# Moving tiles in a weight ring: the first feed-forward tile ahead of two modulation tiles, and three other loads moved

### What is the reference?

```python
for l in range(DEPTH):                        # DEPTH = 2, D_MODEL = 1024, D_FF = 2816
    mod = silu(cond) @ w_mod[l] + b_mod[l]    # 1024 x 6144, in the order sh1, sc1, g1, sh2, sc2, g2
    h = x * (1 + sc1) + sh1
    q, k, v, xb, xc = split(h @ w_in)         # queries, keys, values, LRU input, GLU input
    attn = attend(q, k, v, cache_k, cache_v)  # latent tokens also see cached keys and values
    lru  = bi_rglru(dwconv(xb))               # block weights lru_wa, lru_wx
    conv = conformer_conv(xc)
    y = sum_b(sigmoid(h @ w_merge)_b * (branch_b @ w_branch_b)) @ w_out
    x = layer_norm(ALPHA * x + g1 * y)
    u = dwconv3((x * (1 + sc2) + sh2) @ ffn_w_up)
    g, v = split(u)
    x = layer_norm(ALPHA * x + g2 * ((gelu(g) * v) @ ffn_w_down))
```

### What was edited?

In the list of tiles, `up` tile 0 moves ahead of `mod` tiles 10 and 11. On GpSimd, the load of layer 0's LRU weights moves from before attention to after the call for `mod` tile 5; the load of layer 1's query weights moves from the end of the feed-forward to gate product 16 of 22; the loads of layer 1's cached keys and values move behind the call for `dn` tile 4. TensorE's program is not edited.

```diff
@@ weight_tiles
         names += [(("out", l, j), 8, 512) for j in range(2)]
+        names += [(("up", l, 0), 8, 512)]
         names += [(("mod", l, j), 8, 512) for j in range(ATT_MOD, 12)]
-        names += [(("up", l, j), 8, 512) for j in range(11)]
+        names += [(("up", l, j), 8, 512) for j in range(1, 11)]
@@ pool_program
         for l in range(DEPTH):
             if l > 0:
                 pool.wait_ge(grp, ("fin", l - 1))
-            pool.dma_start(lruw[:], lruw_d[l]).then_inc(ld["lruw"], l)
-            if l > 0:
+                pool.dma_start(lruw[:], lruw_d[l]).then_inc(ld["lruw"], l)
                 pool.wait_ge(h_ok, (l, 0, 7, 1))
                 pool_layer_start(pool, l)
...
             for j in range(4, ATT_MOD):
                 pool_use(pool, ("mod", l, j))
+                if l == 0 and j == 5:
+                    pool.dma_start(lruw[:], lruw_d[l]).then_inc(ld["lruw"], l)
             pool_lru(pool, l)
...
             for c in range(NFF):
                 if c % 2 == 0:
                     pool_use(pool, ("up", l, c // 2))
+                if c == 16 and l + 1 < DEPTH:
+                    pool_queries(pool, l + 1)
...
             if l + 1 < DEPTH:
-                pool_context(pool, l + 1)
-                pool_queries(pool, l + 1)
                 for j in range(4):
                     pool_use(pool, ("mod", l + 1, j))
             pool_use(pool, ("dn", l, 4))
+            if l + 1 < DEPTH:
+                pool_context(pool, l + 1)
             pool_proj_ln(pool, l, "2", "dn", (("dn", l, 5), ("dn", l, 6), ("dn", l, 7)))
```

### What does the profiler show before the change?

One profiled execution on the slowest core, in us unless ns is written; L12 is line 12 of the kernel. 1 busy time (PEld: TensorE's weight loads), 2 busy tenths in 40 slices (PEclk: granted clock), 3 DMA queues, 4 the chain that ended last, 5 costly groups with the idle time before them and its releaser, 6 DMA issues.

```text
span 1225.7 us, 19888 instructions; the slowest of 8 cores (1210.1 to 1225.7 us)
## 1 busy us (share of the span) xinstructions
PE 1114.7 (91%) x7106; PEld 527.4 (43%) x7106; DVE 731.8 (60%) x1170; ACT 640.2 (52%) x722; POOL 251.1 (20%) x266
## 2 busy tenths in 40 slices
PE   0489989999997999997999998999999799999994
PEld 0246534444443444443444653444444344444441
DVE  0345465668558888761357646566755787787154
ACT  1148787854246664541236878775324655545133
POOL 4310011000022333351124001100003133333110
PEclk9999999999998999998999999999999888999998
DMA  9999426345947456549064981533593735552112
GB/s 139 220 170 158 88 60 116 67 89 91 198 91 115 81 108 112 93 73 163 2 112 80 204 179 45 116 78 78 106 200 73 130 70 93 96 109 48 24 44 94
DMA packets 56672, 129.08 MB, mean 105 GB/s; under 512 B 7488, under 2 KB 35712, under 8 KB 52608
## 3 DMA queue, kind: packets, MB, share of 16 engines
q0 software_dynamic: 40896, 98.97, 49.1%
q1 hardware_dynamic: 15680, 28.84, 7.7%
HBM read 202.69 MB, written 10.52 MB: 174 GB/s over the span
## 4 chain that ended last, share of the span: by engine, by line
PE 76%; DMA 9%; DVE 6%; issue 4%; ACT 3%; POOL 1%; SPq 1%; POOLq 0%; ACTq 0%; DVEq 0%
PE ps L153 70%; PE ps L156 6%; DMA sb_wsl<-w_mod 5%; DMA sb_wsl<-wts 4%; ACT sb_arena L162 2%; DVE sb_arena L165 2%; DVE sb_xT L165 1%; DVE sb_arena L171 1%; SPq L189 1%; ACT L162 1%; POOL sb_arena L165 1%; DVE sb_xT L171 0%; DMA sb_upad<-sb_confT 0%; PE ps L159 0%; DVE sb_arena L180 0%
## 5 line engine op out<-in xcount | busy, mean ns | idle before, releaser
L153 PE MATMUL ps<-sb_hT,sb_wsl 128*128 128x512 bf16 x2624 | 603.3, 388 | 26.9 <-DMA sb_wsl<-wts 17.8
L153 PEld LDWEIGHTS ps<-sb_hT,sb_wsl 128*128 128x128 bf16 x2624 | 259.5, 99 | 354.5 <-issue 82.9
L171 DVE SCALAR_TENSOR_TENSOR sb_arena<-ps,sb_vecs,sb_arena 128x1020 f32<-128x1020 f32 x176 | 220.6, 1273 | 58.9 <-ACT sb_arena L162 58.8
L162 ACT ACTIVATE sb_arena<-ps,sb_vecs 128x1024 f32<-128x1024 f32 x104 | 123.6, 1189 | 160.2 <-PE ps L153 78.8
L162 ACT ACTIVATE sb_arena<-ps 128x1024 bf16<-128x1024 f32 (+3 forms) x152 | 132.3, 911 | 62.5 <-PE ps L153 37.9
L171 DVE SCALAR_TENSOR_TENSOR sb_xT<-ps,sb_der,sb_xT 128x512 f32<-128x512 f32 x64 | 47.7, 749 | 139.2 <-PE ps L153 139.0
L162 ACT ACTIVATE sb_arena<-ps,sb_hbm 128x512 f32<-128x512 f32 x96 | 65.4, 687 | 111.3 <-PE ps L153 80.1
L162 ACT ACTIVATE sb_arena<-sb_xT 128x512 bf16<-128x512 f32 x64 | 40.3, 630 | 148.2 <-DVE sb_xT L171 131.9
L189 POOL DMA_DIRECT2D sb_wsl<-wts x67 | 37.4, 558 | 356.6 <-PE ps L153 311.7
L165 DVE TENSOR_TENSOR sb_xT<-sb_xT,sb_arena 128x512 f32<-128x512 f32 x160 | 106.4, 719 | 3.7 <-DVE sb_arena L171 0.5
L162 ACT ACTIVATE sb_arena<-sb_arena 128x1024 bf16<-128x1024 f32 (+2 forms) x88 | 84.4, 972 | 12.3 <-DVE sb_arena L168 6.3
(11 more groups left out here) (120 smaller groups left out, 1190.3 us busy)
## 6 DMA issues: line engine op xcount, KB each, us to landing
sb_wsl<-wts POOLq DMA_DIRECT2D x31, 1024.0 KB, 10.1
sb_wsl<-w_mod POOLq DMA_DIRECT2D x24, 1024.0 KB, 15.9
sb_wsl<-wts POOLq DMA_DIRECT2D x26, 768.0 KB, 9.6
sb_upad<-sb_confT SPq DMA_DIRECT2D x128, 71.3 KB, 2.5
sb_arena<-wts POOLq DMA_DIRECT2D x8, 704.0 KB, 13.0
sb_wsl<-wts POOLq DMA_DIRECT2D x8, 704.0 KB, 11.0
sb_xT<-x POOLq DMA_DIRECT2D x8, 512.0 KB, 34.4
sb_xT<-x SPq DMA_DIRECT2D x8, 512.0 KB, 13.1
```

The source lines that it names most:

```text
L153: return Ins(self.e and self.e.matmul(out, lhsT, rhs, start=start, stop=stop))
L162: return Ins(self.e and self.e.activation(out=out, in_=in_, func=func, **kw))
L171: return Ins(self.e and self.e.scalar_tensor_tensor(out=out, in0=in0, scalar=scalar, in1=in1, op0=op0, op1=op1))
```

### How fast was the old version?

| | before |
|---|---|
| median of 3 runs (lowest, highest) | 1232.33 us (1230.99, 1289.72) |
| profiled execution | 1227.27 us |
| span of its slowest core (core 0) | 1225.7 us |
| spans of its cores | 1210.1 to 1225.7 us |
| TensorE (PE) busy | 1114.7 us, 91% |
| VectorE (DVE), ScalarE (ACT), GpSimd (POOL) busy | 60%, 52%, 20% |
| chain that ended last: PE, DMA, DVE | 76%, 9%, 6% |
| PE waiting for `mod` tiles (`sb_wsl<-w_mod`) | 42.7 us |
| PE waiting for other ring tiles (`sb_wsl<-wts`) | 17.8 us |

### Faster or slower?

The edit cost 1.6% of the run time.

The changed kernel took 1249.9 us (median of 1249.48, 1249.90 and 1252.70) against 1230.99 us (median of 1230.63, 1230.99 and 1232.33): ratio of the means 1.0157, 95% interval 1.0132 to 1.0183. These numbers leave out executions in which one die ran at a lower clock than the other; on the chip of the first four experiments one die was about 1% behind in nearly every execution, of the kernel before too, so those four have ratios of medians without an interval, and the slowest core of its other die puts their kernels in the same order (1223 us before; 1214, 1253, 1225 and 1232 us in the order of the experiments).

The account below looks back on a forecast made before the run. TensorE was taken to bound the feed-forward stage. Losses of 6 and 9 us in each of two layers, minus 5 us of gains, made 25, less some for layer 1's clock: 1255 us, range 1242 to 1267.

Parts of the forecast that it names:

- the first wait: Feed-forward start: TensorE waits for late modulation tile 11, with matmuls, sums and norm after it; 6 us per layer.
- the second: Early feed-forward: TensorE stalls for the third feed-forward tile, issued only after the second gate product; 7 us per layer.
- the clock's rise after it: Feed-forward, after the third tile's stall: TensorE's clock must rise again; 2 us per layer.
- The late place: Feed-forward start: GpSimd's issue after two additions goes to modulation tile 11, landing in 10.7 us; 6 us per layer.
- The ring slides: Feed-forward: look-ahead from the first tile reaches only the second, tiles 3 to 5 wait; nine us per layer with restart.
- What follows the stall: Feed-forward, behind the third tile's stall: 2 us more per layer for the clock to rise again.
- less some: Layer 1: its already throttled clock gives back part of the forecast loss of 25 us; no size given.
- The sum: Whole kernel: 2 x (6 + 9) - 5 = 25 us lost, less some for layer 1's throttled clock.
- The clock after a wait: Feed-forward, after the third tile's stall: matmuls start slowly until the clock rises; 2 us per layer.
- The layer boundary: Between layers: fourth modulation tile's wait starts some 3 us earlier, but context loads precede the needed pair; about 2 us gained.
- The start: Wait at 74.08 us: layer 0's LRU weights no longer stand ahead in the queue; about 3 us gained.

Follow-up runs that it names:

- the first four experiments: Changed kernel with old ring order: 0.997; kernel before with new ring order: 1.023; changed kernel with third feed-forward tile issued earlier: 1.005, with modulation tile 11 earlier: 1.012.

### Why was the prediction right, and where its terms missed?

The main cause, shown: the new order of the ring makes TensorE wait at two places in each layer, for modulation tile 11 and for the third feed-forward tile. With the old order put back and the other moves kept, the kernel took 0.997 of the time before; with the new order alone 1.023 on the same chip. On another chip the new order with the two tiles issued earlier took 0.990, where the whole change measured 1.018.

The mechanism was as predicted. The sizes were not: per layer the prediction added 6 us for the first wait, 7 for the second and 2 for the clock's rise after it. The first term was too large and the last too small.

- **The late place passes to another tile that TensorE needs just as early.** The prediction said that GpSimd's issue behind a late pair sum, which had gone to the first feed-forward tile, is kept for modulation tile 11, which TensorE multiplies ahead of that tile. The trace shows it: issue at 373.14 us in layer 0, a landing of 10.04 us in layer 0 and 8.38 us in layer 1, waits of 7.61 and 5.95 us, where the kernel before waited 3.03 and 3.95 us for the first feed-forward tile. The landing had been put at 10.7 us, and the term of 6 us per layer was too large: from that issue to the end of the first two tiles the slowest core took 46.0 us (373.14 to 419.15) against 41.7 us (374.45 to 416.19), 4.3 more, and in layer 1 42.7 against 42.4 us, 0.3 more. With tile 11 alone issued 9 us earlier the waits for it were gone and the feed-forwards took 175.4 and 174.9 us, against 179.7 and 180.7 with the new order alone on the same chip.
- **The ring slides, and the third feed-forward tile comes late.** The prediction put a stall of 7 us on it. Measured on the slowest core: waits of 8.17 us in layer 0 and 8.51 us in layer 1. With the third tile issued when TensorE was done with the first, both waits were gone, the feed-forwards took 171.8 and 170.8 us on that same chip, and the kernel measured 1.005. This was the larger of the two.
- **What follows the stall was mis-sized.** On the slowest core the rest of layer 0's feed-forward took 129.6 us after the stall (427.32 to 556.93) against 124.3 us (416.19 to 540.51), 5.3 us more and not 2; layer 1's took 130.1 against 129.7 us, since that core of the kernel before ran there at a lower clock already (granted 0.89 over 1000 to 1040 us, where layer 0 had 1.00 over 410 to 440 us). So that core lost 17.7 us in layer 0 and 9.2 us in layer 1, where the prediction had 15 in each and "less some" for the clock. It is not the core to read the sum from alone. On the six cores whose traces hold all 704 matmuls of either feed-forward, the medians say: from tile 10 to the end of the first two tiles 4.4 and 2.4 us more (forecast 6), stalls of 7.2 and 7.5 us (forecast 7), after the stall 4.5 us more in both layers (forecast 2).
- **The sum.** Over the eight cores the median losses were 15.8 and 14.9 us, so the sum of 30 held; a term that was too large and one that was too small made up for each other, which is luck.
- **The clock after a wait.** The windows of the changed kernel on its slowest core (window, length, TensorE's busy time and count, ..., granted clock, DMA share, GB/s):

```profile
427.30:440.00 12.70, 12.68 (x47) 5.24 (x48) 4.41 (x8) 4.21 (x4) 0.65 (x1) 0.78 1.01 161
440.00:480.00 40.00, 40.00 (x179) 17.80 (x178) 29.42 (x43) 23.90 (x22) 14.28 (x10) 0.95 0.60 111
```

  After 8.17 us without a matmul TensorE does 47 in 12.70 us, 0.27 us each, at a mean granted clock of 0.78 (its weight loads come 0.43 us apart at first, twice the later 0.22: the lower of its two levels, 1.2 GHz, then the upper, 2.4 GHz). Against 0.22 us each at full clock this restart costs about 2.3 us beyond the stall (47 x 0.05), near the 2 that were forecast. The Trainium skill, "TensorE: Matmul & The Clock Gate", Part 1, says that the idle array falls to half clock and that activity releases it; the trace agrees. The restart is not the whole: the granted clock falls again while TensorE works without a gap (0.83 over 438.3 to 444.9 us, 0.91 over 465 to 475 and over 520 to 530 us), where the kernel before had 1.00 from 410 to 540 us. In the 129.6 us after the stall 59 matmuls stand 0.26 us apart, about 0.05 us more each than at full clock, which is the other 3 us of the 5.3.
- **The layer boundary.** Forecast: the wait for the fourth modulation tile goes, the context loads then delay the pair sum, about 2 us remain. Measured: 5.11 us of waiting for the tile went, 5.08 us of waiting for the pair sum came in place of 2.06, and the boundary took 28.25 us against 31.15 us on the slowest core, 2.9 us less; over the eight cores it was 1.9 us less.
- **The start.** About 3 us were forecast from taking layer 0's LRU weights out of the queue. TensorE's wait for the first modulation tile inside attention fell from 2.29 to 0.39 us and that work began 2.9 us earlier (85.61 against 88.47 us); on the slowest core 1.3 us of it were left at the first feed-forward, because the last depthwise convolution waited 2.51 us for its input rows instead of 0.53. This step missed on that core. Over the eight cores the gain was 4.4 us. The prediction read the 14.26 and 16.02 us that the late transfers take on the chain as waits; TensorE itself waited 2.29 us at the start and 5.11 us at the boundary.

The time came out 5 us under the 1255 us that were forecast. On the slowest core the feed-forwards lost 27 us and not 30, and the rest of the kernel gave back 4.7 us where 5 were forecast for the moved loads (1.3 ahead of the first feed-forward, 2.9 at the boundary, 0.5 ahead of the second feed-forward), which is the 22.2 us between the profiled spans. The moved loads alone, with the old order put back, were worth 3.3 us (1233.45 against 1236.7 us). The medians of the runs lie 18.9 us apart, as the execution profiled before was itself 3.7 us under its median (1227.27 against 1230.99 us).

### What carries over to other kernels?

In a ring that is filled in list order, moving one tile ahead does not remove a late issue, it hands it to the next tile and shortens the look-ahead behind it; list for each issue point which tile it reaches before and after, and set that beside the order in which the consumer reads. What counts is where the issue stands in the issuing engine's own program: two issues per layer, moved a few instructions earlier, turned 1.018 of the time before into 0.990. When loads are moved off one wait, look at what the issuing engine does next for the bottleneck engine.

### What did the runs show that was not expected?

The clock falls again after the restart, with no wait in between. In the changed kernel six of the eight cores in layer 0 and all eight in layer 1 ran about 40 to 80 of the matmuls behind the third tile's stall 0.26 us apart, where 0.22 is the full clock. In the kernel before only two cores did so, in layer 1 alone (115 matmuls), and with both tiles issued early no core did; there the 576 matmuls behind the first two tiles took 124.3 us in both layers. What lowers the clock in these stretches was not tried.

The two waits add up, though the ratios seem to say more. On one chip the third tile issued early took 7.9 and 9.9 us off the two feed-forwards, set against the new order alone, and tile 11 issued early 4.3 and 5.8 us, together 12.2 and 15.7; both edits took 15.3 and 15.7 us off those of the whole change on another chip. The ratios of the single edits (1.005 and 1.012) must not be set beside the 1.016 of the first chip: on their own chip the new order alone measured 1.023 and the moved loads alone 0.997, from which an estimate of the whole change there is 1.020.

Transfers issued together land in turn. The three tiles and the `dn` tile that GpSimd issued at 417.03 to 419.2 us in the changed kernel, in its DMA view over 410 to 440 us (count, KB, median us to landing):

```profile
sb_wsl<-wts POOLq DMA_DIRECT2D x3, 1024.0 KB, 16.4
sb_arena<-wts POOLq DMA_DIRECT2D x1, 704.0 KB, 25.4
```

The first of the three landed after 10.05 us, the median one after 16.4, the `dn` tile behind them after 25.4. In the kernel before a tile with an issue of its own landed after 8.86 and 9.78 us: the transfers issued behind the late tile hardly slow it, so its wait is its late issue and one landing. The Trainium skill, "DMA: Bandwidth & Descriptors", section "Two DMAs through the same engine are not ordered", says that within one queue of one DMA engine descriptors start in order but are pipelined; the landings, one after the other, agree with the order of the starts.
